# A row-tile stage re-shared among engines: first sum and low split by ScalarE and GpSimd, router products moved into the next tile's half, top-k rounds in a new order, gathers signalled one by one

**Profiler page.** How to read it: one execution, slowest core, us unless ns; L and a number is a source line. 1 busy time by engine, 2 the same in 40 slices (tenths; PEclk the granted TensorE clock), 3 DMA queues, 4 the chain that set the end, 5 groups by cost and what they waited for, 6 DMA issues and landing times.

```text
span 2506.9 us, 45173 instructions
## 1 busy us (share of the span) xinstructions
PE 2433.0 (97%) x18367; PEld 1914.9 (76%) x18367; DVE 1635.8 (65%) x1368; ACT 1344.2 (54%) x1243; POOL 225.8 (9%) x207
## 2 busy tenths in 40 slices
PE   7999999499999999999999999999999999999996
PEld 6988888377777777777777777777777777777775
DVE  5443549676767676767676767676767575767665
ACT  6322332265656565656565656565656565656555
POOL 0020000101010101010101010202020101010201
PEclk9999999699999999999999999999999999999998
DMA  6002242457878787878787787878787878787877
GB/s 202 26 26 70 87 156 93 172 215 269 312 268 314 265 317 264 313 269 307 275 300 281 295 287 288 294 282 299 276 305 271 311 265 316 261 320 261 320 288 284
DMA packets 295968, 628.14 MB, mean 251 GB/s; under 512 B 21360, under 2 KB 72688, under 8 KB 295536
## 3 DMA queue, kind: packets, MB, share of 16 engines
q1 hardware_dynamic: 284160, 587.87, 63.7%
q0 software_dynamic: 11632, 37.51, 5.0%
HBM read 599.10 MB, written 26.21 MB: 249 GB/s over the span
## 4 chain that ended last, share of the span: by engine, by line
PE 92%; DVE 4%; DMA 2%; issue 1%; ACT 1%; POOL 0%; SPq 0%; POOLq 0%; DVEq 0%; ACTq 0%
PE ps L378 21%; PE ps L379 20%; PE ps L380 20%; PE ps L1544 12%; PE ps L1323 9%; PE ps L1552 6%; PE ps L1562 2%; DVE i L1073 1%; DVE v L1071 1%; DVE A L1075 1%; PE ps L1503 1%; DMA raw<-in_w_gate_dram 1%; DMA raw<-in_w_down_dram 1%; PE ps L1571 0%; PE ps L1466 0%
## 5 line engine op out<-in xcount | busy, mean ns | idle before, releaser
L1206 DVE TENSOR_TENSOR spl_l<-raw,spl_h 128x2048 fp32r<-128x2048 f32 x528 | 1209.1, 2292 | 547.6 <-ACT spl_h L791 547.5
L791 ACT ACTIVATE spl_h<-raw 128x2048 fp32r<-128x2048 f32 x528 | 1011.8, 1917 | 589.6 <-PE ps L380 395.9
L378 PE MATMUL ps<-spl_h,xT 128*128 128x512 f32 x1408 | 554.2, 394 | 0.7 <-DVE spl_l L1206 0.7
L379 PE MATMUL ps<-spl_l,xT 128*128 128x512 f32 x1408 | 549.0, 390 | 0.0
L380 PE MATMUL ps<-spl_h,xT 128*128 128x512 f32 x1408 | 548.2, 389 | 0.0
L378 PEld LDWEIGHTS ps<-spl_h,xT 128*128 128x128 f32 x1408 | 264.2, 188 | 75.7 <-issue 18.9
L1544 PE MATMUL ps<-raw,xTs 128*32 128x256 f32 (+1 forms) x6144 | 314.2, 362 | 0.0
L380 PEld LDWEIGHTS ps<-spl_h,xT 128*128 128x128 f32 x1408 | 264.3, 188 | 56.0
L379 PEld LDWEIGHTS ps<-spl_l,xT 128*128 128x128 f32 x1408 | 264.4, 188 | 53.1
L378 PE MATMUL ps<-spl_h,g 128*128 128x512 f32 x704 | 278.3, 395 | 2.7 <-DVE spl_l L1206 2.7
L379 PE MATMUL ps<-spl_l,g 128*128 128x512 f32 x704 | 274.5, 390 | 0.0
(11 more groups left out here) (231 smaller groups left out, 1982.4 us busy)
## 6 DMA issues: line engine op xcount, KB each, us to landing
raw<-in_w_up_dram SPq DMA_DIRECT2D x352, 512.0 KB, 8.6
raw<-in_w_gate_dram SPq DMA_DIRECT2D x352, 512.0 KB, 10.1
raw<-in_w_down_dram SPq DMA_DIRECT2D x176, 1024.0 KB, 13.6
win_raw<-in_w_in_dram SPq DMA_DIRECT2D x16, 512.0 KB, 3.9
xt<-in_x_dram SPq DMA_DIRECT2D x10, 512.0 KB, 8.8
xr<-in_x_dram SPq DMA_DIRECT2D x10, 512.0 KB, 3.9
acc_dram<-xr SPq DMA_DIRECT2D x10, 512.0 KB, 2.7
xn_dram<-xn SPq DMA_DIRECT2D x10, 512.0 KB, 2.9
```

The source lines that it names most:

```text
L378: eng.matmul(o, a_h, b_h, start=first, stop=False, skip_group_check=True)
L379: eng.matmul(o, a_h, b_l, start=False, stop=False, skip_group_check=True)
L791: act.activation(spl_h[:, i % SPL, :], raw[:, slot_of(i), :], ACT.Copy).then_inc(sh_ok, 1)
L1206: dve.tensor_tensor(spl_l[:, i % SPL, :], raw[:, slot_of(i), :], spl_h[:, i % SPL, :].bitcast(F32), ALU.subtract).then_inc(sl_ok, 1)
```

**Starting point.**

| | before |
|---|---|
| median of 3 runs (lowest, highest) | 2511.07 us (2508.27, 2511.11) |
| profiled execution, its own time | 2508.75 us |
| span of the profile, mean granted clock | 2506.9 us, 0.987 |
| busy: TensorE (PE), VectorE (DVE), ScalarE (ACT), GpSimd (POOL) | 2433.0, 1635.8, 1344.2, 225.8 us |
| chain that ended last, by engine | PE 92%, DVE 4%, DMA 2% |

**Task.**

```python
x = x + einsum("bse,ed->bsd", y_mix, w_out)          # y_mix = [rmsnorm(conv), rmsnorm(fourier)]
h = rmsnorm(x, norm_ffn)
logits = einsum("td,de->te", h, w_router)            # 16 experts
aff = softmax(logits, axis=-1)
gates, idx = top_k(aff.T, cap)                       # cap = 128 rows (prompt), 32 rows (sample) per expert
xe = take(h, idx, axis=0)                            # gathered rows of each expert
ye = einsum(silu(xe @ w_gate) * (xe @ w_up), w_down) * gates
out = x + scatter_add(ye, idx); y = rmsnorm(out, norm_final)
```

**Change tried.**

- `first_sum` leaves VectorE: ScalarE copies the first half's product from PSUM, scaled by the row's factor, to a new tile `x1t` (`part`), and GpSimd adds `x1t` to the residual row. TensorE's next first half waits for that copy (`oc_ok`) where it waited for the sum.
- GpSimd makes the low split (`stage_lo`) of tiles 2 to 9; VectorE keeps those of tiles 0 and 1.
- The router products of tile t-1 stand in the middle of tile t's second half, not behind it; the groups' transposes come one tile earlier; the last tile has 20 idle transposes ahead of its turn.
- The top-k rounds are spread over the tiles in a new order, some between `second_sum` and `normed`.
- The turn of `xg` no longer waits for `xgs`, and each has its own semaphore. VectorE's first weight splits wait until GpSimd has issued both gathers (`asked`). The idle transposes ahead of the first gathered rows are 26 where they were 48.
- The loads of `x` at the start signal semaphores of the weight slots (`raw_in`), to save semaphores; the later waits on those count 16 more.

```diff
@@ -522,8 +525,27 @@
                     pool.wait_ge(qs_ok, j - 1)
                 pool.tensor_tensor(qc[:, :], qc[:, :], sqc[:, :], ALU.add).then_inc(qs_ok, 1)
 
+            def stage_lo(t, s):
+                pool.wait_ge(ysh_ok, t * 2 + 2)
+                for h, y in enumerate((yconv, yfour)):
+                    hs = slice(JH * h, JH * (h + 1))
+                    pool.tensor_tensor(ysl[s][:, hs, :], y[:, :, bass.ds(t * P, P)], ysh[s][:, hs, :].bitcast(F32),
+                                       ALU.subtract).then_inc(ysl_ok, 1)
+
+            def first_sum(t, s):
+                pool.wait_ge(r_in[s], 16 * (t // 2 + 1))
+                pool.wait_ge(oc_ok, t + 1)
+                pool.tensor_tensor(xr[:, s, :], xr[:, s, :], x1t[:, :], ALU.add).then_inc(x1_ok, 1)
+
+            pool.wait_ge(ysl_ok, 4)
+            for t in range(TILES):
+                if 1 <= t < TILES - 1:
+                    stage_lo(t + 1, (t + 1) % 2)
+                first_sum(t, t % 2)
+
             def gather(e, prior):
                 pool.wait_ge(xg_ps, prior)
+                pool.wait_ge(xgs_ps, prior)
                 pool.tensor_copy(gidx[:, 0:1], idxT[:, bass.ds(e, 1)]).then_inc(gi_ok, 1)
                 pool.tensor_copy(gidx[:, 1:2], qidxT[:, bass.ds(e, 1)]).then_inc(gi_ok, 1)
                 pool.wait_ge(gi_ok, e * 2)
@@ -559,6 +581,7 @@
                                     bass.IndirectOffsetOnAxis(idxT[:, 0:1], 0)).then_inc(xg_in[0], 16)
             pool.indirect_dma_start(xgs[:, :], None, xn_q,
                                     bass.IndirectOffsetOnAxis(qidxT[:, 0:1], 0)).then_inc(xg_in[1], 16)
+            pool.sem_inc(asked, 1)
             gather(1, 1)
             scatter(0, True)
             with nc.Fori(1, E - 1, engines=(pool.engine,), hint_back_edge=True) as e:
@@ -750,18 +774,24 @@
                 dst = (A0[:, :], A1[0:E, :], A1[32:32 + E, 0:DEC])[n]
                 act.activation(dst, bank(7)[0:E, 0:(HALF, HALF, DEC)[n]], ACT.Copy).then_inc(A_ok[n], 1)
 
+            def part(t):
+                act.wait_ge(oc_done, t + 1)
+                act.wait_ge(rn_a, 2)
+                act.wait_ge(x1_ok, t + 1)
+                act.activation(x1t[:, :], bank(0, 2), ACT.Copy, scale=rn[:, 0, t:t + 1]).then_inc(oc_ok, 1)
+
             def rows(t, s):
                 if t + 1 < TILES:
                     stage_hi(t + 1, 1 - s)
-                for n in range(2):
-                    if t == GROUPS[n][1] + 1:
-                        group_exp(n)
+                if t < TILES:
+                    part(t)
                 if t >= 1:
                     act.wait_ge(nT_ps, t + 2)
                     act.wait_ge(lg_ps, t)
                     act.activation(xnT[:, :, :], bank(4, 2).rearrange("p (k t) -> p k t", k=KD), ACT.Copy).then_inc(nT_ok, 1)
                 for n in range(2):
-                    if t == GROUPS[n][1] + 1:
+                    if t == GROUPS[n][1]:
+                        group_exp(n)
                         group_rows(n)
                 if t < TILES:
                     act.wait_ge(x2_ok, t + 2)
@@ -793,6 +823,7 @@
             def gathered_hi(n):
                 act.wait_ge(xg_ps, n)
                 act.activation(xT[:, 0, :, :], bank(4, 2).rearrange("p (k c) -> p k c", k=KD), ACT.Copy).then_inc(xTh_ok, 1)
+                act.wait_ge(xgs_ps, n)
                 act.activation(xTs[:, :, :].rearrange("p (q h) c -> p h q c", q=QS),
                                bank(2)[:, 0:2 * P].rearrange("p (h q c) -> p h q c", h=2, q=QS), ACT.Copy).then_inc(xTs_ok, 1)
 
@@ -1074,12 +1105,6 @@
                     dve.wait_ge(top_ok[h], 3 * r + 2)
                     dve.match_replace(A[0:n, :], v[0:n, rs], A[0:n, :], -2.0).then_inc(top_ok[h], 1)
 
-            def first_sum(t, s):
-                dve.wait_ge(r_in[s], 16 * (t // 2 + 1))
-                dve.wait_ge(oc_done, t + 1)
-                dve.scalar_tensor_tensor(out=xr[:, s, :], in0=bank(0, 2), scalar=rn[:, 0, t:t + 1],
-                                         in1=xr[:, s, :], op0=ALU.mult, op1=ALU.add).then_inc(x1_ok, 1)
-
             def second_sum(t, s):
                 dve.wait_ge(x1_ok, t + 2)
                 dve.wait_ge(of_done, t + 3)
@@ -1100,20 +1125,25 @@
                 dve.wait_ge(lg_ps, t + 2)
                 dve.tensor_copy(aff[:, 0, t:t + 1, :], bank(6)[:, 0:E]).then_inc(lg_ok, 1)
 
-            def rows(t, s, staged, mid, late):
-                if t + 1 < TILES:
-                    stage_lo(t + 1, 1 - s)
-                if staged:
-                    top(0, *staged)
-                first_sum(t, s)
+            def rows(t, s, early, mid, between, late, after):
+                if early:
+                    top(*early)
                 if mid:
                     top(*mid)
-                second_sum(t, s)
+                logits(t - 1)
+                for n in range(2):
+                    if t == GROUPS[n][1]:
+                        dve.wait_ge(lg_ok, t)
+                        group_shift(n)
+                        if between:
+                            top(*between)
+                        group_share(n)
                 if late:
                     top(*late)
+                second_sum(t, s)
+                if after:
+                    top(*after)
                 normed(t, s)
-                if t >= 1:
-                    logits(t - 1)
 
             stage_lo(0, 0)
             wo_lo(JH)
@@ -1126,7 +1156,6 @@
             dve.reciprocal(rn[:, 0, :], rm[:, 0, :]).then_inc(rn_a, 1)
             dve.wait_ge(rn_a, 2)
             dve.wait_ge(gffn_in, 32)
-            first_sum(0, 0)
             second_sum(0, 0)
             normed(0, 0)
             dve.memset(A1[:, :], -1.0).then_inc(pad_rt, 1)
@@ -1137,42 +1166,24 @@
             dve.memset(qidxf[:, :], 0.0)
             for q in range(QS):
                 dve.memset(qoff[32:48, q * CAPS:(q + 1) * CAPS], float(QS * SEQ + q)).then_inc(pad_rt, 1)
-            for t in range(1, 5):
-                rows(t, t % 2, None, None, None)
-
-            dve.wait_ge(lg_ok, 4)
-            group_shift(0)
-            stage_lo(6, 0)
-            group_share(0)
-            first_sum(5, 1)
-            top(0, 0, 2)
-            second_sum(5, 1)
-            top(0, 2, 1)
-            normed(5, 1)
-            logits(4)
-            rows(6, 0, (3, 1), (0, 4, 2), (0, 6, 1))
-            rows(7, 1, (7, 1), (0, 8, 2), (0, 10, 1))
-            rows(8, 0, (11, 1), (0, 12, 2), (0, 14, 1))
-
-            dve.wait_ge(lg_ok, 8)
-            group_shift(1)
+            for t in range(1, 4):
+                rows(t, t % 2, None, None, None, None, None)
+            rows(4, 0, None, None, None, None, (0, 0, 1))
+            rows(5, 1, (0, 1, 3), None, None, (0, 4, 1), (0, 5, 1))
+            rows(6, 0, (0, 6, 2), None, None, (0, 8, 1), (0, 9, 1))
+            rows(7, 1, (0, 10, 3), None, None, (0, 13, 1), (0, 14, 1))
             top(0, 15, 1)
-            group_share(1)
-            first_sum(9, 1)
             dve.wait_ge(top_ok[0], CAP // 8 * 3)
             dve.tensor_scalar(i0f[:, :], i0[:, :], -float(HALF), None, ALU.add).then_inc(cast_ok, 1)
-            top(1, 0, 2)
-            second_sum(9, 1)
-            top(1, 2, 1)
-            normed(9, 1)
-            logits(8)
-            top(1, 3, 2)
+            rows(8, 0, None, None, None, None, (1, 0, 1))
+            rows(9, 1, (1, 1, 3), None, None, (1, 4, 1), (1, 5, 1))
+            top(1, 6, 3)
             logits(9)
             dve.wait_ge(lg_ok, TILES)
             group_shift(2)
-            top(1, 5, 1)
+            top(1, 9, 1)
             group_share(2)
-            top(1, 6, 10)
+            top(1, 10, 6)
 
             dve.wait_ge(top_ok[1], CAP // 8 * 3)
             dve.wait_ge(pad_rt, 1 + QS)
@@ -1279,6 +1290,7 @@
             for s in range(2):
                 dve.wait_ge(xn_out[s], 16 * (TILES // 2 + 1))
                 dve.wait_ge(acc_out[s], 16 * (TILES // 2 + 1))
+            dve.wait_ge(asked, 1)
             split_lo(0, 0)
             split_lo(0, 1)
             gathered_lo(1)
@@ -1427,44 +1439,53 @@
                     project(n, 512, T)
 
 
-            def half(t, s, h, done):
+            def half(t, s, h, done, between=None):
                 wh, wl = ((woc_h, woc_l), (wof_h, wof_l))[h]
                 for k in range(JH):
+                    if k == JH // 2 and between is not None:
+                        between()
                     for n in range(2):
                         cs = slice(n * 512, (n + 1) * 512)
                         last = three(pe, bank(2 * h + n), ysh[s][:, JH * h + k, :], ysl[s][:, JH * h + k, :],
                                      wh[:, k, cs], wl[:, k, cs], k == 0, k == JH - 1)
                 last.then_inc(done, 1)
 
-            def rows(t, s, before):
-                if before != "end":
-                    pe.wait_ge(ysl_ok, t * 2 + 1)
-                    pe.wait_ge(x1_ok, t + 1)
-                    half(t, s, 0, oc_done)
```

(82 more changed lines are left out.)

**Predicted.** The prediction took VectorE's top-k rounds to bound the stage before the first expert, with matmul-bound work after it. Its terms -8.8, +4.0 and -2.8 summed to -7.6 us, giving 2503.5 us, range 2498.5 to 2508.5.

**After the run.** About level: a run takes 0.45% less time than it did.

| | before | changed |
|---|---|---|
| median (lowest, highest) of 5 runs each | 2509.48 us (2507.22, 2511.11) | 2497.81 us (2496.5, 2498.72) |
| ratio, 95% interval | | 0.9955 (0.9944 to 0.9966) |
| span of the profile | 2506.9 us | 2496.9 us |

The ratio is 11.3 us of 2509 (interval 8.5 to 14.1). The kernel became faster, as forecast, and by more: the range ended at 2498.5 us.

What follows compares the result with a forecast made beforehand.

Steps and rivals of the forecast that it cites:

- VectorE's rounds set the end of this stage: Row tiles before the first expert: VectorE sets the pace from tile 5; top-k rounds of 2.28 us run until 475.9 us.
- Ten rounds in place of 13, and the last logits hidden, -8.8 us behind the norm: After the last row tile's norm: ten rounds stay, three hiding the last logits; 33.0 us become about 24.2, so -8.8.
- The last norm 4 us later, +4.0: End of the row tiles: part of the gain is given back, as the last norm comes an estimated 4 us later.
- three reasons: For +4.0: five-round tiles 5, 7, 9 overfull; a round between second sum and norm; router products before the last second sum.
- the forecast's own sum: Whole kernel: -8.8 behind the norm, +4.0 for the later norm and -2.8 for the gathers give -7.6 us.
- the two other terms: The -8.8 us behind the last norm and the -2.8 us at the gathers.
- The gathers, -2.8 us: Before the first expert: splits held until both gathers are asked, row turns not waiting for the second gather, save 2.8 us.
- The idle turns fewer cost nothing: Before the first expert: 22 idle turns fewer lie in a wait, costing nothing if the clock is back when it begins.
- The way to no gain: Row tiles: GpSimd slow or hindering VectorE, each tile waiting over 1 us; near 2511 us. Within 0.2%: 0.21; slower: 0.07.

**Why the direction was right and the size was wrong.**

The main cause: three top-k rounds of the second list (a round is max, index and replace on VectorE, 2.28 us) left the stretch behind the last row tile's norm, where nothing else runs on the path, for tiles in which VectorE had been freed of 2.6 us of sums and splits each. Behind the norm 10 rounds are left where 13 were, and the lists end 9.06 us earlier, counted from the first tile's turn. With the rounds alone put back (work of every engine as changed) the lists ended 6.46 us later and the kernel took 2503.85 us instead of 2497.81. With the sums and splits alone put back on VectorE they ended 6.11 us later and it took 2502.25 us. Either half without the other leaves about 3 of the 9 us, so the two work together: the order says where rounds go, and the freed engine makes them fit. What is left with the rounds put back, 2.60 us, is mostly the wait of 2.26 us for the last logits, which the new order fills with rounds. No run moved the router products or the softmax groups alone.

Point by point, as the prediction had it:

1. **VectorE's rounds set the end of this stage, and all behind it is matmul-bound, so a gain here arrives whole: right.** From the first expert's matmul to the end it took 2011.7 us before and 2012.1 after. That VectorE also sets the pace of the tiles from tile 5 on does not hold: in the kernel before, TensorE was busy without a gap in tiles 5 to 8 (13.62 to 14.09 us from turn to turn), and only the stretch from tile 9 on hung on VectorE.
2. **Ten rounds in place of 13, and the last logits hidden, -8.8 us behind the norm: right.** From the last norm to the lists' end 34.36 us became 25.10, that is -9.26. VectorE's wait of 2.26 us for the last logits is gone.
3. **The last norm 4 us later, +4.0: wrong, and this is the miss.** It came 0.20 us later (+122.91 against +122.71 from the first turn). The prediction gave three reasons and one figure for them, an estimate without terms.
   - Tiles with five rounds were taken to overrun TensorE's work and to push the norm back. Tiles 5 and 7 took 13.80 and 13.62 us from turn to turn, where tiles 5 to 8 had taken 13.62 to 14.09 before, with VectorE busy 13.33 and 13.15 us, and TensorE did not wait for a norm in them. Such tiles do overrun on a VectorE that is not relieved: with the sums and splits back on it they took 16.09 us, and the last norm came 6.17 us later than before.
   - A round between the second sum and the norm was charged as a delay, but the kernel before has one there too, in every tile from 5 on. Its tile 6 took 3.53 us from second sum to norm with that round (395.11 to 398.64 us), and the last tile of the changed kernel takes the same 3.53. ScalarE squares and roots the row meanwhile; the round ends 0.65 us behind the root in the last tile of the changed kernel (442.38 against 441.73 us). The last tile of the kernel before took 4.38 us, because a ScalarE table load of 1.28 us stood in this place (at 439.65 us; the exponentials of a group ran in the same tile). With the group a tile earlier, the load fell into tile 8.
   - The router products ahead of the last second sum were a new cost, 1.85 us of TensorE in the trace before, but TensorE's wait of 1.56 us for the group's softmax, which had stood in the same tile, went with the group. The last second sum came 1.05 us later. With the three rounds put back, where VectorE waits for TensorE there, it came 0.63 later than before, so about 0.4 of the 1.05 is VectorE's own work.

   With +0.2 for +4.0 the forecast's own sum is -11.4 us, and 11.3 was measured. So close a match is in part luck, as the two other terms were off by -0.5 and +0.7 us in the traces. Of the 5.7 us between the forecast 2503.5 and the measured 2497.81, 3.8 are this term; 1.6 are the starting point, 2511.07 us from three runs of the kernel before, where five runs gave 2509.48.
4. **The gathers, -2.8 us: right in kind and nearly in size.** With the gathers' part alone on the kernel before (the two turns signalled apart, the splits waiting for the requests, 26 idle turns for 48), the stretch from the lists' end to the expert was 2.90 us shorter; in the changed kernel 2.08. What counts is which comes first: the first gather's request on GpSimd took 2.90 us behind a running split of VectorE and 1.03 ahead of it. With the wait ahead of the splits taken away it took 2.90 again, and only 0.34 of the 2.08 us was left. The splits are not held until both gathers are asked, though (see the last section).
5. **The idle turns fewer cost nothing, if the clock is back when the expert begins: right alone, not met in the whole.** With the gathers' part alone the 24 idle turns between the gathered rows and the expert took 4.44 us, 4.45 before. In the changed kernel they took 5.33, at the lower of TensorE's two clock levels (1.2 of 2.4 GHz, granted 0.50 from 479.80 to 484.78 us, after an idle of 1.98 us ahead of the gathered rows); these 0.9 us are about what 2.08 lacks to 2.90. With three rounds put back the same 24 turns took 3.66 us behind an idle of 2.21 us, so neither the number of idle turns ahead nor that idle decides it; what does is not settled.
6. **The way to no gain, GpSimd too slow or in VectorE's way: did not come.** GpSimd's sum took 2.38 us and its two splits about 1.8 and 1.3 us, some 5.5 us of a 13.7 us tile. No wait of TensorE or VectorE in the row tiles ended on GpSimd, and a round beside its work still took 2.28 us.

**What to carry to other kernels.**

When an engine's serial chain (here top-k rounds) ends a stage, count what of it is left after the last thing that must come first, and move links of it ahead of that point; freeing the engine made room for them here, but its free time brought next to nothing until links were moved into it. Before charging a moved piece as a delay, look in the trace before whether it already stands in that gap, and what the other engines do there: here a round stood there all along, and in the last tile of the kernel before a square, a table load and a root hid it whole. And when two small instructions race for something, a start a quarter of a microsecond later on one engine can give the other two microseconds.

**What the runs showed that was not expected.**

- The wait that "holds the splits until both gathers are asked" does not do that. The semaphore is raised by an instruction behind both requests in GpSimd's program, yet VectorE's split began at 470.90 us, together with the first request and 3.2 us before the second one ended (472.24 + 1.85). All that it does is move the split from 0.26 to 0.49 us behind the lists' last copy (`gateT`), which lets the first request in ahead of it.
- A request that met a running split ended about 0.9 us after that split. With the splits not held, two of them took 4.42 us from 470.30, so the first ends at about 472.5, and the request at 473.43; before, the same two from 478.98 put the first's end at about 481.2, and the request ended at 482.11. The changed kernel's request for the second expert ended at 484.12, the split that it met at 483.28.
- The chain of waits of the changed kernel does not show the last rounds: it has GpSimd in "issue" for 23.68 us from 446.97 us, where GpSimd waits for several semaphores and the lists' `gateT` was the last of them. The timeline of VectorE was the view to go by.
